# Modulation sums by columns of ones in four column groups, and four moves of gating work

## The diff under test

The sum over partitions took each quarter of `mod_sum` as weights and a column of ones as the moving operand. Now the ones, repeated to 32 columns, are the weights, each quarter of `mod_sum` moves, and the four results lie in four groups of 32 partitions; ScalarE copies them (`mod_row_act`), and a product with every 32nd column of the identity turns them into four columns (`mod_turn_pe`). In the last product's stream, VectorE reads the block before the last after two steps of the last block (`late_last`). The read of `x_o` comes one step later. The first sigmoid and product of `glu` stand beside the second, and the steps of the first attention are spread otherwise (`ATT1_AT`). The blocks of `x_ga` are stored as they are and their sigmoids taken in the stream `x_zb`.

```diff
@@ -665,7 +666,7 @@
         MOD_BLOCK = tuple(range(8)) + (8,) + tuple(range(8)) + (9, 10, 11)
         N_MODS = len(MOD_BLOCK)
-        MOD_SUM_AT, MOD_ADD_AT = 2, 3
+        MOD_SUM_AT, MOD_ROW_AT, MOD_TURN_AT, MOD_ADD_AT = 2, 3, 4, 5
@@ -718,14 +719,23 @@
             pe.wait_ge(mod_used, p * 16 + 16)
             pe.wait_ge(mod_added, p + 1)
             for t in range(4):
-                mm = pe.matmul(pst[:, 3, t:t + 1], mod_sum[:, t * P:(t + 1) * P], ones_col[:], start=True, stop=True)
+                mm = pe.matmul(pst[32 * t:32 * t + 32, 3, 0:P], ones_col[:].broadcast_to([P, 32]), mod_sum[:, t * P:(t + 1) * P], start=True, stop=True)
             mm.then_inc(mod_summed, 1)
+
+        def mod_row_act(act, p):
+            act.wait_ge(mod_summed, p * 2 + 1)
+            act.activation(mod_sum[:, 0:P], pst[:, 3, 0:P], ACT.Copy).then_inc(mod_copied, 1)
+
+        def mod_turn_pe(pe, p):
+
+            pe.wait_ge(mod_copied, p + 1)
+            pe.matmul(pst[:, 3, P:P + 4], mod_sum[:, 0:P], ident[:, 0:P:32], start=True, stop=True).then_inc(mod_summed, 1)
         def mod_add_dve(dve, mod):
             p, blk, v = mod
-            dve.wait_ge(mod_summed, p + 1)
+            dve.wait_ge(mod_summed, p * 2 + 2)
             t = bass.ds(blk * 4, 4)
-            dve.tensor_tensor(mod_col[:, t, v], pst[:, 3, 0:4], b_mod_col[:, t], ALU.add).then_inc(mod_added, 1)
+            dve.tensor_tensor(mod_col[:, t, v], pst[:, 3, P:P + 4], b_mod_col[:, t], ALU.add).then_inc(mod_added, 1)
         def mod_scale_dve(dve):
             dve.wait_ge(mod_added, N_MODS + 1)
@@ -792,7 +802,10 @@
                     act.wait_ge(cn_rstd, 2 * n_use + 1)
                 else:
-                    split_ahead(act, s, 16, i, 16, LEAD, 8 + LEAD)
+                    for j in range(8):
+                        split_ahead(act, s, 16, i, 16, j + LEAD, j + LEAD + 1)
+                        if last is not None and j == MOD_ROW_AT:
+                            mod_row_act(act, last[0])
                 act.wait_ge(w_used, c + 8)
@@ -848,6 +861,8 @@
                     if done[0] == MOD_SUM_AT:
                         mod_sum_pe(pe, last[0])
+                    elif done[0] == MOD_TURN_AT:
+                        mod_turn_pe(pe, last[0])
                 block_product(pe, s, c, act_hi, act_lo, 0, 8, p, between if last is not None else None,
@@ -949,8 +964,10 @@
                         for p in (2 * q - 2, 2 * q - 1):
                             rows_turn_pe(pe, 1, p)
-                    if not chained and q == 0 and j in (2, DOWN_CHUNKS - 3):
+                    if not chained and q == 0 and j in (2, DOWN_CHUNKS - 5):
                         mod_sum_pe(pe, N_MODS - 1 - int(j == 2))
+                    if not chained and q == 0 and j in (6, DOWN_CHUNKS - 2):
+                        mod_turn_pe(pe, N_MODS - 1 - int(j == 6))
                     if q == 1 and j == 0:
@@ -980,6 +997,8 @@
                 for j in range(LEAD, DOWN_CHUNKS + LEAD):
                     round_chunk(act, s1 + DOWN_CHUNKS * q + j)
+                    if not chained and q == 0 and j in (LEAD + 3, DOWN_CHUNKS):
+                        mod_row_act(act, N_MODS - 1 - int(j == LEAD + 3))
                     if q == 0 and j == TURN_AT + LEAD:
@@ -1003,10 +1022,10 @@
                         lo_tiles(dve, n_use, NB - 1)
                     if not chained and q == 0 and j in MOD_LAST_AT:
-                        if j == LEAD + 4:
+                        if j == LEAD + 6:
                             mod_add_dve(dve, (N_MODS - 2, MOD_BLOCK[-2], 0))
                         mod_pair_dve(dve, n_use, last_mod, MOD_LAST_AT.index(j))
-                    elif not chained and q == 0 and j == DOWN_CHUNKS + 1:
+                    elif not chained and q == 0 and j == DOWN_CHUNKS + LEAD - 1:
                         mod_add_dve(dve, last_mod)
@@ -1068,7 +1087,7 @@
             pairs(pe, name, body, between is not None, 0 if turning is None else 1)
-        def stream_split(eng, name, fetch=None, between=None, unrolled=False, after=None, late=None):
+        def stream_split(eng, name, fetch=None, between=None, unrolled=False, after=None, late=None, late_last=False):
@@ -1093,8 +1112,13 @@
                     if after is not None:
                         for j in range(nch):
+                            if j == 2:
+                                fetch_waiting()
                             split_ahead(eng, s + nch * m, 2 * nch, None, nch, j + LEAD, j + LEAD + 1)
                             after(eng, nch * m + j + LEAD)
+                        if late_last and s + nch * m == LAST_BLOCK - nch:
+                            waiting.append((c + nch * (m + 1), (m, i * 2 + m, p)))
+                            continue
                     elif between is None:
@@ -1230,7 +1254,7 @@
         ATT1_STEPS = N_PAIRS1 + 4
-        ATT1_AT = (1, 2, 2, 2, 3, 3, 1, 0)
+        ATT1_AT = (1, 1, 2, 2, 3, 3, 2, 0)
         ATT1_FIRST = tuple(sum(ATT1_AT[:j]) for j in range(9))
@@ -1802,8 +1826,6 @@
                         act.wait_ge(at_fetched, N_PAIRS1)
                         norm_act(act, "att", att, junk_lo_half)
-                    elif s == ATT1_STEPS + 1:
-                        glu_sigmoid_act(act, 0)
                 round_chunk(act, s0 + LEAD + j)
@@ -1818,7 +1840,6 @@
                     elif s == ATT1_STEPS + 1:
                         norm_diag_dve(dve, "att")
-                        glu_product_dve(dve, 0)
                 rest_chunk(dve, s0 + LEAD + j)
@@ -2760,13 +2781,29 @@
             return fetch
+        SG_A_AT = 10
+
+        def sg_a_later(act):
+
+            n = [0]
+
+            def between():
+                blk = n[0] - SG_A_AT
+                n[0] += 1
+                if 0 <= blk < 4:
+                    act.wait_ge(fetched[blk % 2], AT["x_ga"][1] + blk // 2 + 2)
+                    o = sg_a[:, :, blk * BLK:(blk + 1) * BLK]
+                    act.activation(o, o, ACT.Sigmoid).then_inc(sg_a_done, 1)
+            return between
+
         def ba_fetch(dve):
             def fetch(m, blk, p):
                 o = sg_a[:, :, bass.ds(blk * BLK, BLK)]
+                dve.wait_ge(sg_a_done, 4)
                 dve.tensor_tensor(o, o, acc[:, m, :, :], M_).then_inc(fetched[m], 1)
             return fetch
-        bb_prod = sem("bb_prod")
+        bb_prod, sg_a_done = sem("bb_prod"), sem("sg_a_done")
@@ -2890,7 +2927,8 @@
             glu_act(act)
             turn_act(act, "att", gains[:, 2, 8:16], dst=8, tiles=range(4))
-            glu_sigmoid_act(act, 1)
+            for m in range(2):
+                glu_sigmoid_act(act, m)
             turn_act(act, "att", gains[:, 2, 8:16], dst=8, tiles=range(4, 8))
@@ -2926,8 +2964,8 @@
             stream_split(act, "x_q", store(lambda blk: qb_nat[:, :, bass.ds(blk * BLK, BLK)]), between)
             stream_split(act, "x_z", gated_act(act, ACT.Silu, 4), between, late=2)
-            stream_split(act, "x_ga", sg_fetch(act, sg_a), spread(attention2_step_act, act, ATT2_STEPS, "x_ga"), late=2)
-            stream_split(act, "x_zb", gated_act(act, ACT.Silu, 8))
+            stream_split(act, "x_ga", store(lambda blk: sg_a[:, :, blk * BLK:(blk + 1) * BLK]), spread(attention2_step_act, act, ATT2_STEPS, "x_ga"), late=2)
+            stream_split(act, "x_zb", gated_act(act, ACT.Silu, 8), sg_a_later(act))
             stream_split(act, "x_gb", sg_fetch(act, sg_b), ha_ahead(turn_act, act, 24))
@@ -2956,7 +2994,8 @@
             glu_dve(dve)
             turn_dve(dve, "att", gains[:, 2, 8:16], dst=8, tiles=(2, 3))
-            glu_product_dve(dve, 1)
+            for m in range(2):
+                glu_product_dve(dve, m)
             turn_dve(dve, "att", gains[:, 2, 8:16], dst=8, tiles=range(4, 8))
@@ -2977,7 +3016,7 @@
             between = spread(mlstm_step_dve, dve, MLSTM_STEPS, "x_kv", "x_o")
             stream_split(dve, "x_kv", between=between)
-            stream_split(dve, "x_o", gated_dve(dve, ha, 0, "o"), between, late=2)
+            stream_split(dve, "x_o", gated_dve(dve, ha, 0, "o"), between, late=3)
             head_norm_dve(dve)
@@ -2989,7 +3028,7 @@
             stream_split(dve, "ba", ba_fetch(dve), turned_later(dve, turn_dve, "ob", OB_AT))
             stream_split(dve, "bb", bb_fetch(dve), turned_later(dve, turn_dve, "merge", MERGE_AT))
-            stream_split(dve, "wo", wo_fetch(dve), after=merge_last(turn_dve))
+            stream_split(dve, "wo", wo_fetch(dve), after=merge_last(turn_dve), late_last=True)
             end_dve(dve)
```

More of the change, by code:

```diff
@@ L199, in build @@
         mod_ready = [sem("mod_ready0"), sem("mod_ready1")]
-        mod_used, mod_summed, mod_added, mod_done = (sem("mod_" + n) for n in ("used", "summed", "added", "done"))
+        mod_used, mod_summed, mod_copied, mod_added, mod_done = (
+            sem("mod_" + n) for n in ("used", "summed", "copied", "added", "done"))
         cx_loaded, cx_ready, cx_turned, cx_hi, cx_lo = (
```

## The program it belongs to

```python
h = h + 0.5 * swiglu(rmsnorm(h, ffn1_norm), ffn1_w_gate, ffn1_w_up, ffn1_w_down)   # 2048 x 5504
...
y = gelu(y); y_ssm = y * sigmoid(y @ ssm_w_glu + ssm_b_glu)
...
h = h + 0.5 * swiglu(rmsnorm(h, ffn2_norm), ffn2_w_gate, ffn2_w_up, ffn2_w_down)
x = rmsnorm(h, final_norm)
...
shift, scale, gate = split(silu(c) @ w_mod + b_mod, 3)          # w_mod 2048 x 6144
shift_c, scale_c, gate_c = split(silu(c_ctx) @ w_mod + b_mod, 3)  # gate_c is not used
u = layer_norm(x) * (1 + scale) + shift;   p = u @ w_in
...
y_a = (sigmoid(o_a) * rms_norm(h_a) * silu(z_a)) @ w_ba
y_b = (o_attn * silu(z_b)) @ w_bb
out = (sigmoid(g_a) * y_a + sigmoid(g_b) * y_b) @ w_out
x_new = layer_norm(ALPHA * x + gate * out, ln_w, ln_b)
```

## Where the time went without the edit

| | before |
|---|---|
| time, median of 3 runs (lowest to highest) | 3228.34 us (3228.19 to 3228.96) |
| profiled execution: its time, its span | 3225.86 us, 3223.7 us |
| TensorE matmul busy | 3185.3 us, 99% |
| TensorE weight load busy | 2627.2 us, 81% |
| VectorE / ScalarE / GpSimd busy | 2061.8 us, 64% / 1482.1 us, 46% / 491.1 us, 15% |
| granted TensorE clock, mean | 0.998 |
| chain of work that ended last | TensorE 96%, VectorE 2%, ScalarE 1%, issue 1% |

### One profiled run, no edit

The page is one execution under the profiler, slowest core; times in us unless marked ns, Lnnn a source line. Parts: engine busy times, 40 slices in busy tenths (PEclk is TensorE's granted clock), DMA queues, the critical chain, the costliest instruction groups (busy, mean ns, idle before and its releaser), DMA issues.

```text
span 3223.7 us, 42317 instructions
## 1 busy us (share of the span) xinstructions
PE 3185.3 (99%) x15432; PEld 2627.2 (81%) x15432; DVE 2061.8 (64%) x2484; ACT 1482.1 (46%) x1838; POOL 491.1 (15%) x743
## 2 busy tenths in 40 slices
PE   8999999999998999999999999999999999999998
PEld 7888888888777888888988888888878877888886
DVE  6777775556886567777876464656666754445556
ACT  4444444444336444344445345544455554544443
POOL 1111116947660001111100000000000100000000
PEclk9999999999999999999999999999999999999999
DMA  7888885556442678888876565546866643665654
GB/s 244 279 275 277 280 256 196 196 189 196 144 152 85 198 232 277 279 279 276 274 261 215 188 189 178 180 136 177 165 150 190 189 131 98 176 197 182 210 182 150
DMA packets 317405, 655.37 MB, mean 203 GB/s; under 512 B 20872, under 2 KB 29328, under 8 KB 316608
## 3 DMA queue, kind: packets, MB, share of 16 engines
q1 hardware_dynamic: 290480, 555.91, 53.5%
q0 software_dynamic: 26768, 97.35, 12.5%
HBM read 647.93 MB, written 2.10 MB: 202 GB/s over the span
## 4 chain that ended last, share of the span: by engine, by line
PE 96%; DVE 2%; ACT 1%; issue 1%; POOL 0%; DMA 0%; SPq 0%; DVEq 0%; ACTq 0%; POOLq 0%
PE acc L276 24%; PE acc L278 24%; PE acc L277 24%; PE pst L972 2%; PE acc L974 2%; PE pst L974 2%; PE acc L972 2%; PE acc L973 2%; PE pst L973 2%; PE pst L2723 1%; PE pst L2705 1%; PE pst L2415 1%; PE pst L781 1%; PE pst L721 0%; DVE w_lo L244 0%
## 5 line engine op out<-in xcount | busy, mean ns | idle before, releaser
L244 DVE TENSOR_TENSOR w_lo<-w_raw,w_hi 128x1024 fp32r<-128x1024 f32 x1060 | 1318.1, 1247 | 957.6 <-ACT w_hi L237 948.5
L237 ACT ACTIVATE w_hi<-w_raw 128x1024 fp32r<-128x1024 f32 x1060 | 1120.9, 1059 | 1451.6 <-PE acc L278 1150.7
L276 PE MATMUL acc<-w_hi,act_hi 128*128 128x512 f32 (+1 forms) x3360 | 1325.6, 395 | 4.0 <-DVE w_lo L244 4.0
L278 PE MATMUL acc<-w_hi,act_lo 128*128 128x512 f32 (+1 forms) x3360 | 1304.4, 388 | 0.0
L277 PE MATMUL acc<-w_lo,act_hi 128*128 128x512 f32 (+1 forms) x3360 | 1302.7, 388 | 0.0
L276 PEld LDWEIGHTS acc<-w_hi,act_hi 128*128 128x128 f32 x3360 | 631.9, 188 | 132.1 <-issue 9.0
L278 PEld LDWEIGHTS acc<-w_hi,act_lo 128*128 128x128 f32 x3360 | 631.5, 188 | 129.7
L277 PEld LDWEIGHTS acc<-w_lo,act_hi 128*128 128x128 f32 x3360 | 632.4, 188 | 122.3 <-issue 0.5
L696 POOL DMA_DIRECT2D mod_ring<-in_w_mod x160 | 115.7, 723 | 956.5 <-DVE pst L712 704.4
L712 DVE SCALAR_TENSOR_TENSOR pst<-mod_ring,c_act,pst 128x512 f32<-128x512 f32 x280 | 210.7, 753 | 5.0
L972 PE MATMUL pst<-w_hi,g_hi 128*128 128x512 f32 x344 | 136.1, 396 | 0.0
(11 more groups left out here) (462 smaller groups left out, 2436.4 us busy)
## 6 DMA issues: line engine op xcount, KB each, us to landing
w_raw<-in_w_in SPq DMA_DIRECT2D x400, 512.0 KB, 3.7
w_raw<-in_ffn_w_down SPq DMA_DIRECT2D x168, 512.0 KB, 3.7
w_raw<-in_ffn_w_gate SPq DMA_DIRECT2D x160, 512.0 KB, 4.7
w_raw<-in_ffn_w_up SPq DMA_DIRECT2D x160, 512.0 KB, 4.8
mod_ring<-in_w_mod POOLq DMA_DIRECT2D x160, 512.0 KB, 5.2
w_raw<-in_w_out SPq DMA_DIRECT2D x64, 512.0 KB, 4.2
w_raw<-in_w_branch_a SPq DMA_DIRECT2D x32, 512.0 KB, 4.0
w_raw<-in_w_branch_b SPq DMA_DIRECT2D x32, 512.0 KB, 4.5
```

The lines of the kernel that those rows point to most:

```text
L237: act.activation(weight_tiles(s)[0], w_raw[:, s % SLOTS, :], ACT.Copy).then_inc(w_hi_done, 1)
L244: dve.tensor_tensor(lo, w_raw[:, s % SLOTS, :], hi.bitcast(F32), ALU.subtract).then_inc(w_lo_done, 1)
L276: pe.matmul(o, xh, wh, start=k == 0, stop=False)
L278: mm = pe.matmul(o, xl, wh, start=False, stop=k == 2 * nch - 1)
```

## Timing with the edit

Slower: a run takes 0.58% more time than it did.

| | before | after |
|---|---|---|
| time, median of 4 runs (lowest to highest) | 3228.27 us (3226.07 to 3228.96) | 3246.14 us (3245.87 to 3249.30) |
| ratio after to before, 95% interval | | 1.0058 [1.0044, 1.0072] |
| profiled execution: its time, its span | 3225.86 us, 3223.7 us | 3245.87 us, 3243.7 us |
| TensorE matmul busy / ScalarE busy | 3185.3 / 1482.1 us | 3187.0 / 1479.1 us |

What follows compares the result with a forecast made beforehand. TensorE, busy 99% of the span, was taken to bound the kernel. Eighteen loop passes at +1.4 us make +25 us, less 7 us from the other moves, +18 us: 3246 us, range 3237 to 3255.

Steps and rivals of the forecast that it cites:

- the other moves: Outside the new sums: can win only waits, 9.1 us in all, of which 7 expected with what the second attention may give.
- The sign: Whole kernel: slower by 18 us; chances slower 0.88, within 0.2% 0.06, faster 0.06.
- A pass: Each modulation pass in the two feed-forward loops: stall 1.5 plus turn 0.5 less saving 0.6, net +1.4 us.
- The stall: Feed-forward loops, behind chunk 3: TensorE stands from 117.25 to about 118.75 waiting for ScalarE's copy, 1.5 us a pass.
- The turn behind it: After the copy in each loop pass: TensorE loads the row's weights with nothing to hide behind, an estimated 0.5 us.
- The saving of the sum itself: Column sums of a modulation pass: eight records fall from 0.95 us to about 0.3, saving some 0.6 us a pass.
- The down product: Two passes in the down product: keep at least one chunk between copy and turn and lose nothing.
- The glu move: Turns of the attention output behind the glu: can win only the waits there, 2.3 and 1.9 us.
- The second attention: Second attention: may give something, counted without its own size within the 7 us expected of the other moves.
- The last product: Last product: can win only its wait, 1.8 us.
- The later read of `x_o`: Numerators of the scan: can win only the waits there, 3.1 us.
- The other side that was named: If the copy is ready when asked for: 18 stalls vanish, 20 passes save 6 us, with the 7 us 3215 us.

## Afterwards

### Why the prediction was right

The prediction was 3246 us, by 25 us that 18 passes of the new sums cost, most of it stalls, less 7 us that the other moves win; measured were 3246.14. The sign and the mechanism held. That the time came out to within 0.2 us is luck: the forecast had neither 3.1 us lost in the down product nor some 3 us more won by the other moves, and these cancel.

**The main cause: TensorE asks for a copy that its own last chunk has only just released.** The new sums need a copy on ScalarE between the sum and the turn into columns. In ScalarE's program the copy stands behind the round of a weight chunk, which waits until TensorE has used chunk 3 of the product. In the trace after, the sum was done at 111.28 us, yet the copy started at 117.95, behind the round of 116.99. TensorE asks for the copy directly after chunk 3. So it stands for the round (1.06 us), the copy (0.26) and the signals there and back, in each of 18 passes: 23.8 us of waits in the trace, none of them in the kernel before. With the turn one chunk later, everything else as changed, the kernel took 3219.0 us, 27.1 less; with the copy one step earlier and the turn in its place, 3218.6. Either way round, one step of distance between maker and taker removes the loss. The rival, that ones as weights and the extra turn are themselves dear on TensorE, falls by the same two runs, which do all of that work.

**A pass was forecast at +1.4 us and cost 1.46; the terms were less good than their sum.** The stall, forecast as 1.5, was 1.47. The turn behind it, forecast as 0.5 without a row for it, took 0.35 there, and 0.23 in the runs where its copy is ready in time. The saving of the sum itself, forecast as 0.6, was 0.92 - 0.56 = 0.36. The eight records do overlap, as sixteen records with 32 weight columns in the first mixer of the kernel before suggested (0.57 us for all), but the price of such an insertion is not its busy time. By the starts of the plain matmuls on either side, entering and leaving it cost too: 0.56 us for records that are busy for 0.42.

**The down product was said to lose nothing; it lost 3.1 us.** This product ends the second feed-forward block, and the last two passes are summed in it. Its two sums do have a chunk between copy and turn and do not wait. The step left out is the next one, VectorE's add of the last column, which the change moved to the very end of the first quarter. The rows of TensorE, ScalarE and VectorE there after the change:

```profile
1692.13 0.39 PE L991 MATMUL acc<-w_hi,g_lo 128*128 128x512 f32 x1
1695.07 0.50 PE L989 MATMUL pst<-w_hi,g_hi 128*128 128x512 f32 x1 [2.54 <-DVE mod_col L738]
...
1692.62 1.06 ACT L238 ACTIVATE w_hi<-w_raw 128x1024 fp32r<-128x1024 f32 x1 [0.33 <-PE acc L991]
...
1693.71 1.23 DVE L245 TENSOR_TENSOR w_lo<-w_raw,w_hi 128x1024 fp32r<-128x1024 f32 x1 [0.17 <-ACT w_hi L238]
1694.86 0.15 DVE L738 TENSOR_TENSOR mod_col<-pst,b_mod_col 128x4 f32<-128x4 f32 x1
```

It is the same error of order. TensorE wants the column right after the quarter's last chunk (1692.13), and the add stands behind the rest of a chunk whose round this very chunk releases. In the kernel before, the add stood earlier and the next quarter's first matmul did not wait:

```profile
1671.43 0.15 DVE L728 TENSOR_TENSOR mod_col<-pst,b_mod_col 128x4 f32<-128x4 f32 x1
...
1673.06 0.39 PE L972 MATMUL pst<-w_hi,g_hi 128*128 128x512 f32 x1
```

With the old sums, adds and all, and the other moves kept, the wait was gone and the kernel took 3217.7 us. The add's place alone was not tested, and the 0.6 us beyond the wait of 2.5 are not explained.

**The other moves were given 7 us; they gave about 10.** With the old sums and the other moves kept, the kernel took 3217.7 us, 10.3 less than the 3228.0 of the kernel before in the same series. Rows of the kernel before, waits of TensorE and then one window (length, busy times of five engines, granted clock, DMA share, GB/s):

```profile
PE pst L1246 <- DVE row_max L1317: 2.8, 3, 2.3
PE pst L2723 <- DVE ob L2749: 2.5, 3, 0.8
...
PE pst L1258 <- ACT probs_t L1290: 1.0, 1, 1.0
PE pst L1763 <- DVE k_t L1224: 0.9, 1, 0.9
```

```profile
1028.00:1032.00 4.00, 4.00 (x15) 3.27 (x14) 3.66 (x6) 1.78 (x3) 0.00 (x0) 0.57 0.53 194
```

The glu move gave 6.8 us by the traces, more than the 4.2 us of waits that were counted for it, and with it alone undone the changed kernel took 9.2 us more (9.5 between the traces, 6.8 of them across glu). Waits fell by 5.1 us there (8.9 to 3.8), because the respread attention steps also wait less, and the other 1.7 us go with the granted clock, which had fallen behind the waits in the kernel before (0.57 over 1028 to 1032) and stayed at 1.00 after the change. The remaining moves were not undone one by one; what follows is read from the two traces. The second attention gave 3.1 us, of which the waits for the output's read (L2723) were 2.5. With the sigmoids of `x_ga` moved out of that stream, ScalarE switches its function table there once and no longer eight times, at 1.28 us each; that these switches held up the read is likely but was not tested. The last product gave 0.5 of the 1.8: the late read stands ahead of the rests of the last two chunks, and TensorE waits 1.3 us for those instead. The later read of `x_o` gave 0.2 of the 3.1 us of waits in the scan. The forecast spread its 7 us over the named waits, but only two of the four moves earned their share.

The whole distance of the two spans, in program order: 13.1 (first loop) - 6.8 (glu) + 12.8 (second loop) + 3.1 (down product) + 1.6 - 0.2 (scan) - 3.1 (second attention) - 0.5 (last product) = 20.0 us. The 1.6 is one stretch of lower clock at a place that the change does not touch.

**The other side that was named, 3215 us without the stalls, came out at 3219.0 and 3218.6** when the stalls were taken away. It had counted 6 us of saving in the sums where 18 passes give 2.6, and had not seen the 2.5 us in the down product; the other moves made up for 3 us of this. So the new form of the sums is worth next to nothing even when it is well placed: with the old form the kernel took 3217.7 us, with the new one and no stalls 3219.0, their ranges overlapping. The gain of 0.3% over the kernel before lies in the other moves.

### What to carry to other kernels

When a step on another engine is put into a chain, write down for the maker and the taker which event releases each. If the maker's queue stands behind work that the taker's own last step releases, the taker waits for all of that work, however short the new step is; here one step of distance was worth 27 us and cost nothing that the runs show. Look for the same pattern at every later link of the chain. An insertion into a full stream of matmuls is priced by the starts of the plain matmuls on either side, not by its busy time.

### What was not expected of the hardware

Short stretches of lower clock come and go between traces of nearly the same program. After the change, granted clock as the sixth number behind the length:

```profile
2256.00:2260.00 4.00, 4.00 (x27) 3.34 (x25) 1.72 (x2) 1.81 (x2) 0.00 (x0) 1.00 0.65 171
2260.00:2262.00 2.00, 2.00 (x7) 1.58 (x7) 0.73 (x1) 0.00 (x0) 0.00 (x0) 0.59 0.67 210
2262.00:2264.00 2.00, 2.00 (x7) 1.58 (x6) 0.00 (x0) 0.00 (x0) 0.00 (x0) 0.56 0.71 243
```

Matmuls of 512 columns start 0.43 us apart there, against 0.23 at a granted clock of 1.00: the lower of the two levels, 1.2 GHz, for eight of them, some 1.6 us in all. From 2264 on the clock is at 1.00 again. TensorE did not stand ahead of it; it made turns of 8 by 8 elements, sixteen records in 1.95 us. The kernel before made the same turns and its clock stayed at 1.00. The Trainium skill, "TensorE: Matmul & The Clock Gate", section "Wait — 56ns, not 53.3ns?", gives 426.7 ns from start to start for 512 columns at the lower level and 215.7 at the upper; the first agrees with the 0.43 here, the second is a little under the 0.227 of this kernel. Two such stretches would make the gap between runs of one kernel (3216.2 and 3219.3 us with the later turn); that was not measured. The profiled executions do differ: up to the last matmul the one with the later turn (3216.2 us) and the one with the earlier copy (3216.3) have one such stretch each, at 2374 to 2378 and 2230 to 2236, and the one with the old sums (3217.9) has two, at 2230 to 2236 and 2374 to 2380, each with a granted clock of 0.50 for 2 us. So a difference of 1 or 2 us does not rank these kernels. No run here settles why one execution has a stretch where another has none.
